# Modulation rows of the last stage: four broadcast loads a tile, or spread over the partitions by TensorE

## The chip, the cores and the metric

One core of a Trainium2 chip runs the whole kernel. The metric is the device time of one execution in microseconds (us); the median of several is given. Engines are named as in the profile: PE is TensorE, DVE is VectorE, ACT is ScalarE, POOL is GpSimd, SP is SyncE, which here only issues transfers.

## What is computed

One layer of a decoder for 1024 prompt tokens and 8 sequences of 8 sample tokens, width 1024, everything float32. From the reference, cut to what the last stage computes:

```python
mod = jax.nn.silu(c) @ w_ada + b_ada
shift1, scale1, gate1, shift2, scale2, gate2 = jnp.split(mod[:, None, :], 6, axis=-1)
...
mix = jnp.concatenate([hA.reshape(B, T, W_A), att.reshape(B, T, W_B)], axis=-1).astype(x.dtype) @ w_out
x = x + gate1 * mix
h2 = rmsnorm(x, norm2_g) * (1 + scale2) + shift2
x = x + gate2 * peer(h2, peer_wq, peer_keys, peer_u, peer_v)
```

The conditioning c is one vector for the prompt and one for each sample sequence, so gate1, scale2, shift2 and gate2 are the same row of 1024 values for all prompt tokens, and one of 8 rows for the samples. In peer every token has 8 heads; each takes the 16 best of 128 x 128 experts by two products with sub-keys, and each of these 128 picks needs the expert's rows of peer_u and peer_v: a dot product with h2, a gelu, a gate, and the row of peer_v scaled by it and summed.

## The kernel before

Four stages follow each other, with a barrier between them. The last one, stage3 (from L1098), takes tiles of 128 tokens: eight of the prompt, and a ninth, packed one with the 64 sample tokens, which fills 128 partitions by holding every sample token twice and takes 64 picks of each half. `each` (L1161) runs the tiles as a software pipeline: tile(i, n) does the picks of tile i and, between them, the search for tile n = i + 1 (output projection, gated residual, norm, queries, the best 16). A first call, tile(None, 0), is a prologue with a search and no picks, and the last, tile(8, None), has 64 picks and no search.

A pick c is a chain over all engines, counted by c in each engine's own loop. GpSimd gathers the 8 KB rows of 128 experts (1.05 MB) into a slot of a ring of six (L1265), as soon as TensorE has released the slot. VectorE multiplies with h2 and sums (L1632), ScalarE forms the weight and a diagonal matrix (L1452 to L1456), TensorE multiplies that with the second half of the rows into PSUM banks 0 and 1 (L1372) and releases the slot. Every engine works its queue strictly in order, so a step of the search that waits at pick c holds up all picks behind it on that engine. The places of the steps are constants (L1086): transposes of the mix rows at picks 1 and 2, the output projection at 6 to 13 (L1295, two of its sixteen products a pick, into banks 3 and 4), x1 = x + gate1 * projection on VectorE at 11 to 16 (L1492, L1495), square, Ln and Exp on ScalarE at 18 (L1399 to L1401), h2 at 21 and 23 (L1503, L1507), its transposes at 26 and 27, queries and their search from 30 to 97, places until 112, hand-over at 118 and at the end. Between the picks of the first seven tiles also run the steps of the samples' attention (`sample`), one every 8 picks from pick 24 on, with a load of 0.5 MB each.

SyncE issues for each tile, in this order (`tile`, L1201): when y of the tile before has landed in memory, mix, x1 and gate1 (into mod_a); when the mix rows have been transposed, gain2 into the mix buffer (L1221); when x1 is there, shift2 into mod_a (L1223) and the store of x1 to memory; when h2 is there and that store has landed, gate2 into mod_a (L1232) and x1 back; then the attention's loads; then the store of y. The modulation rows come from `mod_rows` (L1157): a part of the table in memory, with one row repeated for 128 partitions by a zero stride, or 8 rows each repeated 8 times. For the packed tile each load is made twice, once for each half of the partitions (`load`, L1182).

```python
def mod_rows(part, kind):
    at = scratch["mod"].ap()[:, part * D:(part + 1) * D]
    return at[0:1].broadcast_to((P, D)) if kind == "p" else bc(at[1:NC9], 1, DS)
```

Of the kernel before, what the change touches and what calls it, by code (L numbers as in the profile page):

```python
# [19 lines left out]
P = 128  # L20
# [1067 lines left out]
C_PLACE = 98  # L1088
C_EARLY = 118
# [8 lines left out]
def stage3(nc, block, sig, mem, psum, const, ins, outs, scratch):  # L1098
# [9 lines left out]
    mod_a = work.take(D)  # L1108
# [4 lines left out]
    hot = work.take(4 * TOPK, TOPK)  # L1113
# [24 lines left out]
    s_sq = s_probs[:, 4 * HD:5 * HD]  # L1138
    s_rows = ring[0:NS, 0].rearrange("p a n -> p (a n)")[:, 0:2 * W_B]
# [17 lines left out]
    def mod_rows(part, kind):  # L1157
        at = scratch["mod"].ap()[:, part * D:(part + 1) * D]
        return at[0:1].broadcast_to((P, D)) if kind == "p" else bc(at[1:NC9], 1, DS)
# [21 lines left out]
    def _(sp):  # L1181
# [19 lines left out]
        def tile(i, n):  # L1201
            if n is not None:
                r = out_rows(n)
                kind = "s" if packed(n) else "p"
# [8 lines left out]
                load(mod_a, mod_rows(2, kind), n, "gate1_in")  # L1213
                if i is None:
                    sp.dma_start(keys_t, ins["keys"]).then_inc(sig["keys_in"], 16)
# [11 lines left out]
            if i is not None:  # L1227
                r = out_rows(i)
                kind = "s" if packed(i) else "p"
# [41 lines left out]
    def _(pe):  # L1271
        ident = const["ident"]

        def search(n, c):

            if c in (C_TURN, C_TURN + 1):
# [88 lines left out]
        def tile(i, n):  # L1365
            for c in range(picks_of(i)):
                if i is not None:
# [19 lines left out]
    def _(act):  # L1387
# [91 lines left out]
    def _(dve):  # L1479
        v = nc.vector  # L1480

        def search(n, c, chain):
            R = slice(0, P)
            if C_X1 <= c < C_X1 + 6:
                half, phase = (0, c - C_X1) if c < C_X1 + 3 else (1, c - C_X1 - 4)
                cols = slice(half * 512, (half + 1) * 512)
                if phase == 0:
                    if half == 0:
                        dve.wait_ge(sig["gate1_in"], landed(n))
# [246 lines left out]
```

## Time and profile before

| what | value |
|---|---|
| runs shown, median (lowest to highest of 3) | 4336.72 us (4324.58 to 4340.13) |
| the profiled execution, its own time | 4328.58 us |
| its span | 4326.7 us |
| granted TensorE clock, mean | 0.936 of full speed |
| busy TensorE, VectorE, ScalarE, GpSimd | 80%, 56%, 34%, 28% |
| moved by the queue of the gathers | 1158.84 MB |
| moved by the hardware queue with the most traffic | 214.70 MB |

The last stage begins at about 1042 us, its first gather at 1169 us. Times in rows are from the start of the span. A product with a 512-column float32 operand stands in the profile as two matmul records. Tiles are counted by their picks: the first tile has the picks of prompt tile 0 and ends with the first store of y, and "the tile of the samples" is the eighth, with the search for the packed tile between its picks.

### The profile page before, as it was taken

Reading aid. Unit: us, or ns where it says so; the run is one execution under the profiler, and the core shown is the slowest. Engines: PE = TensorE matmul, PEld = TensorE weight load, DVE = VectorE, ACT = ScalarE, POOL = GpSimd, SP = SyncE. Lnnn points to the kernel's source line nnn. Section 1 sums busy time; section 2 is a strip of 40 time slices with the busy share of each in tenths; the row PEclk is TensorE's granted clock in tenths of the full one; section 3 lists DMA queues with packets and bytes.
Section 4 is the critical chain, followed back from the end, with each engine's and each line's share of the span. In section 5 each row is a group of like instructions: output and inputs, shape, how many; then the busy total and the mean of one; then the engine's idle time right before and its main releaser. Section 6 shows DMA issues by size and latency. Waiting matters only on the chain. (4 is left out here: it accounts for less than half of the span.)

```text
span 4326.7 us, 38747 instructions
## 1 busy us (share of the span) xinstructions
PE 3449.1 (80%) x12528; PEld 1779.3 (41%) x12528; DVE 2415.3 (56%) x5647; ACT 1488.5 (34%) x4287; POOL 1220.8 (28%) x1141
## 2 busy tenths in 40 slices
PE   4999994776588878878887887887788788778877
PEld 3666662454434334424433442443344244234322
DVE  0455551432757746655664665567467557647744
ACT  0244332333133333333333333333333333433333
POOL 0000002000043433333333333333334333333433
PEclk6899996888799999999999999999999999999999
DMA  7254448203299999999999999999999999999998
GB/s 286 89 198 162 153 148 283 82 8 142 103 409 401 406 367 407 374 384 401 372 406 366 399 374 385 403 375 397 377 382 398 376 390 400 380 358 392 394 376 369
DMA packets 202645, 1392.19 MB, mean 322 GB/s; under 512 B 25526, under 2 KB 26358, under 8 KB 57410
## 3 DMA queue, kind: packets, MB, share of 16 engines
q0 software_dynamic: 161760, 1158.84, 66.9%
q1 hardware_dynamic: 38666, 214.70, 14.0%
q10 hardware_dynamic: 2016, 16.16, 0.9%
q8 instruction: 100, 1.64, 0.2%
q14 instruction: 103, 0.84, 0.1%
HBM read 1362.56 MB, written 98.33 MB: 338 GB/s over the span
## 5 line engine op out<-in xcount | busy, mean ns | idle before, releaser
L1372 PE MATMUL psum<-mem 128*128 128x512 f32 x4352 | 2147.9, 624 | 579.9 <-ACT mem L1456 579.1
L1265 POOL DMA_INDIRECT mem<-in_experts,mem x1088 | 1189.7, 1093 | 2411.0 <-PE psum L1372 1888.2
L1632 DVE CUSTOM_DVE_ANT_0 mem<-mem 128x1024 f32<-128x1024 f32 x1088 | 1313.9, 1220 | 761.1 <-DMA mem<-in_experts,mem 752.1
L1372 PEld LDWEIGHTS psum<-mem 128*128 128x128 f32 x4352 | 780.8, 195 | 1598.4 <-ACT mem L1456 862.9
L1452 ACT ACTIVATE mem<-mem 128x1 f32<-128x1 f32 x1088 | 219.2, 201 | 1646.0 <-DVE mem L1632 1644.8
L1456 ACT ACTIVATE mem<-mem 128x128 f32<-128x128 f32 x1088 | 436.8, 401 | 35.6
L1313 PEld LDWEIGHTS psum<-mem 128*128 128x128 f32 x2304 | 304.0, 194 | 125.6 <-issue 124.5
L541 PE MATMUL psum<-mem 128*128 128x512 f32 (+3 forms) x864 | 339.6, 543 | 2.1 <-DVE mem L664 1.2
L1453 ACT ACTIVATE mem<-mem 128x1 f32<-128x1 f32 x1088 | 320.2, 294 | 35.4
L1313 PE MATMUL psum<-mem 128*128 128x128 f32 x2304 | 306.0, 278 | 0.7 <-ACT mem L1396 0.7
L541 PEld LDWEIGHTS psum<-mem 128*128 128x128 f32 (+1 forms) x864 | 149.0, 190 | 163.5 <-issue 161.9
L1513 DVE COPY mem<-psum 128x128 f32<-128x128 f32 x144 | 41.9, 291 | 296.7 <-PE psum L1322 296.7
L443 POOL DMA_DIRECT2D qkv_rows<-mem x9 | 5.1, 563 | 568.9 <-DVE mem L787 520.2
L1561 DVE MAX8 mem<-mem 128x8 f32<-128x128 f32 (+1 forms) x432 | 146.2, 338 | 12.6
L572 PE MATMUL psum<-mem 128*128 128x128 f32 (+1 forms) x1152 | 149.0, 296 | 0.0
L572 PEld LDWEIGHTS psum<-mem 128*128 128x128 f32 x1152 | 146.1, 211 | 1.0 <-issue 0.2
L1562 DVE FIND_INDEX8 mem<-mem 128x8 uint32<-128x128 f32 (+1 forms) x432 | 142.9, 331 | 0.0
L1295 PE MATMUL psum<-mem 128*128 128x512 f32 x288 | 137.2, 603 | 7.0 <-DMA mem<-in_w_out 7.0
L1407 ACT ACTIVATE mem<-psum 128x128 f32<-128x128 f32 x144 | 40.2, 279 | 276.7 <-PE psum L1313 276.7
L1052 DVE CUSTOM_DVE_ANT_0 mem<-psum,mem 128x128 f32<-128x128 f32 (+7 forms) x64 | 48.3, 755 | 126.0 <-PE psum L943 125.7
L995 ACT ACTIVATE mem<-mem 128x128 f32<-128x128 f32 (+7 forms) x64 | 49.6, 775 | 191.7 <-DVE mem L1063 191.4
L943 PE MATMUL psum<-mem 64*128 64x512 f32 (+3 forms) x192 | 86.0, 562 | 26.2 <-ACT mem L987 26.2
(261 smaller groups left out, 2316.5 us busy)
## 6 DMA issues: line engine op xcount, KB each, us to landing
out_k_s<-in_cache_k SPq DMA_DIRECT2D x8, 4080.0 KB, 17.6
out_v_s<-in_cache_v SPq DMA_DIRECT2D x8, 4080.0 KB, 29.8
mem<-in_w_ada SPq DMA_DIRECT2D x24, 1024.0 KB, 12.2
mem<-in_keys_t SPq DMA_DIRECT2D x40, 512.0 KB, 8.4
mem<-in_vals SPq DMA_DIRECT2D x40, 512.0 KB, 8.2
mem<-mod_rows SPq DMA_DIRECT2D x34, 512.0 KB
mem<-in_experts,mem POOLq DMA_INDIRECT x1088, 9.8
mem<-in_w_in ACTq DMA_DIRECT2D x8, 1796.0 KB, 30.5
```

Of the source, the lines that this page charges most:

```text
L541: mm = nc.tensor.matmul(psum[0:rows, bank, at:at + n], h_t[:, k, 0:rows], w_in[:, k, col:col + n], start=k == 0, stop=k == KD - 1)
L572: mm = nc.tensor.matmul(psum[:, c // 4, c % 4 * P:c % 4 * P + rows], w_in[:, k, O_QK + c * P:O_QK + (c + 1) * P], h_t[:, k, 0:rows], start ...
L1265: pool.indirect_dma_start(out=ring[:, s].rearrange("p a n -> p (a n)"), out_offset=None, in_=ins["experts"][:, :], in_offset=bass.Indirect ...
L1295: mm = nc.tensor.matmul(psum[:, 3 + half], turned[:, k], w_out[:, k, half * 512:(half + 1) * 512], start=k == 0, stop=k == KD - 1)
L1313: mm = nc.tensor.matmul(psum[:, 5, j % 4 * P:j % 4 * P + P], w_q[:, k, j * NKEY:(j + 1) * NKEY], turned[:, k], start=k == 0, stop=k == KD - 1)
L1372: mm = nc.tensor.matmul(psum[:, half], diag[:, c % 4], ring[:, c % N_SLOTS, 1, half * 512:(half + 1) * 512], start=c == 0, stop=c == picks ...
L1452: chain.link(a.activation(weight[:, c:c + 1], dots[:, c:c + 1], ACT.Gelu))
L1453: chain.link(a.activation(weight[:, c:c + 1], weight[:, c:c + 1], ACT.Copy, scale=gate[:, c:c + 1]))
L1456: a.activation(diag[:, c % 4], spread, ACT.Copy, scale=weight[:, c:c + 1]).then_inc(sig["diag"], 1)
L1561: chain.link(v.max(values[:, at:at + 8], src))
L1562: chain.step(v.max_index(places[:, at:at + 8], values[:, at:at + 8], src))
L1632: v.tensor_tensor_reduce(row, row, h2, 1.0, 0.0, ALU.mult, ALU.add, dots[:, c:c + 1]).then_inc(sig["dots"], 1)
```

## The change

The four parts of the table (gate1, shift2, gain2, gate2), nine rows each, are loaded once, in the prologue, into one buffer `mod_rows`, each part at a multiple of 32 partitions; the rest of the buffer is zero. Where a part is needed, TensorE multiplies a matrix that has a one in the row of the part for every output partition (one column of the identity, repeated by a zero stride, for a prompt tile; four small matrices built once by VectorE for the packed tile) with the buffer, in two halves of 512 columns, into PSUM banks 2 and 5 or 3 and 4. gate1 is copied from there to a buffer `gated` by ScalarE; the other three are read by VectorE from PSUM. The buffer of `hot` is shared with `gated`.

```diff
@@ stage3
+C_GATE1, C_GAIN2, C_GATE2 = 5, 18, 5
...
-    mod_a = work.take(D)
+    gated = work.take(D)
+    hot = gated.rearrange("p (a b) -> p a b", a=4 * TOPK)
...
-    hot = work.take(4 * TOPK, TOPK)
+    mod_rows = work.take(D)
...
+    seq_pick = s_probs[:, 0:4 * P].rearrange("p (a n) -> p a n", a=4)
...
+    MOD_PARTS = {"gate1": 2, "shift2": 3, "gain2": 4, "gate2": 5}
+    MOD_PLACE = {name: 32 * k for k, name in enumerate(MOD_PARTS)}
+
+    def picker(name, i):
+
+        at = MOD_PLACE[name]
+        if i == NT:
+            return seq_pick[:, list(MOD_PARTS).index(name)]
+        return const["ident"][:, at:at + 1].broadcast_to((P, P))
@@ sync, tile
-                load(mod_a, mod_rows(2, kind), n, "gate1_in")
                 if i is None:
+                    sp.wait_ge(sig["mod_fill"], 1)
+                    for name, part in MOD_PARTS.items():
+                        sp.dma_start(mod_rows[MOD_PLACE[name]:MOD_PLACE[name] + NC9], scratch["mod"].ap()[:, part * D:(part + 1) * D]).then_inc(sig["mod_in"], 16)
                     sp.dma_start(keys_t, ins["keys"]).then_inc(sig["keys_in"], 16)
...
-                sp.wait_ge(sig["turned_ps"], 4 * n + 2)
-                load(mix, mod_rows(4, kind), n, "gain2_in")
                 sp.wait_ge(sig["x1"], n + 1)
-                load(mod_a, mod_rows(3, kind), n, "shift2_in")
                 sp.dma_start(scratch["x1"].ap()[rows_at(n), :], x1[0:r]).then_inc(sig["x1_out"], 16)
...
-                sp.dma_start(mod_a[0:r], mod_rows(5, kind)).then_inc(sig["gate2_in"], 16)
@@ tensor
+        def spread(name, i, banks):
+
+            for half in range(2):
+                mm = nc.tensor.matmul(psum[:, banks[half]], picker(name, i), mod_rows[:, half * 512:(half + 1) * 512], start=True, stop=True)
+            mm.then_inc(sig[name], 1)
+
         def search(n, c):
 
+            if c == C_GATE1:
+                if packed(n):
+                    pe.wait_ge(sig["seq_pick"], 2 * len(MOD_PARTS))
+                if n == 0:
+                    pe.wait_ge(sig["mod_in"], 16 * len(MOD_PARTS))
+                pe.wait_ge(sig["turned"], 4 * n + 2)
+                spread("gate1", n, (2, 5))
+            if c == C_GAIN2:
+                pe.wait_ge(sig["x1"], n + 1)
+                spread("gain2", n, (3, 4))
+            if c == C_GAIN2 + 1:
+                spread("shift2", n, (2, 5))
...
+                    if n >= 2:
+                        pe.wait_ge(sig["y"], n - 1)
...
+                    if c == picks_of(i) - C_GATE2:
+                        if n is not None:
+                            pe.wait_ge(sig["found"], 2 * HEADS * (n + 1))
+                        elif i:
+                            pe.wait_ge(sig["y"], i)
+                        spread("gate2", i, (3, 4))
@@ scalar, search
+            if c in (C_GATE1 + 2, C_GATE1 + 3):
+                half = c - C_GATE1 - 2
+                if half == 0:
+                    act.wait_ge(sig["gate1"], n + 1)
+                    if n:
+                        act.wait_ge(sig["idx_next"], n)
+                a.activation(gated[:, half * 512:(half + 1) * 512], psum[:, (2, 5)[half]], ACT.Copy).then_inc(sig["gate1_in"], 1)
@@ vector, search
-                    chain.step(v.tensor_tensor(mod_a[R, cols], psum[R, 3 + half], mod_a[R, cols], ALU.mult))
+                    chain.step(v.tensor_tensor(gated[R, cols], psum[R, 3 + half], gated[R, cols], ALU.mult))
...
-                chain.step(v.scalar_tensor_tensor(out=h2_next[R], in0=x1[R], scalar=rs[R], in1=mix[R], op0=ALU.mult, op1=ALU.mult))
+                dve.wait_ge(sig["gain2"], n + 1)
+                chain.step(v.scalar_tensor_tensor(out=h2_next[R], in0=x1[R], scalar=rs[R], in1=psum[R, 3:5].rearrange("p a n -> p (a n)"), op0=ALU.mult, op1=ALU.mult))
...
-                v.tensor_tensor(h2_next[R], h2_next[R], mod_a[R], ALU.add).then_inc(sig["h2"], 1)
+                for half in range(2):
+                    cols = slice(half * 512, (half + 1) * 512)
+                    op = v.tensor_tensor(h2_next[R, cols], h2_next[R, cols], psum[R, (2, 5)[half]], ALU.add)
...
+        def sequence_picks():
+
+            dve.wait_ge(sig["s_rs"], PAIRS)
+            for k, name in enumerate(MOD_PARTS):
+                at = MOD_PLACE[name] + 1
+                for copy in range(2):
+                    dst = seq_pick[:, k, copy * NS:(copy + 1) * NS].rearrange("p (b s) -> p b s", b=DB)
+                    v.tensor_copy(dst, bc(const["ident"][:, at:at + DB], 2, DS)).then_inc(sig["seq_pick"], 1)
...
+                if c == 0 and n is not None and packed(n):
+                    sequence_picks()
...
-                chain.link(v.tensor_tensor(mix[0:r], mix[0:r], mod_a[0:r], ALU.mult))
+                chain.link(v.tensor_tensor(mix[0:r], mix[0:r], psum[0:r, 3:5].rearrange("p a n -> p (a n)"), ALU.mult))
...
+        v.memset(mod_rows, 0.0).then_inc(sig["mod_fill"], 1)
```

## Rows read from the trace of the kernel before

**Rows 1.** The page: GB/s in 40 equal slices of the span, and a DMA issue
```profile
GB/s 286 89 198 162 153 148 283 82 8 142 103 409 401 406 367 407 374 384 401 372 406 366 399 374 385 403 375 397 377 382 398 376 390 400 380 358 392 394 376 369
...
mem<-mod_rows SPq DMA_DIRECT2D x34, 512.0 KB
```

**Rows 2.** Timeline, quiet stretch of the third tile: start, length, engine, line [idle before <-releaser]
```profile
2264.65 0.94 POOL L1265 DMA_INDIRECT mem<-in_experts,mem  x1 [1.56 <-PE psum L1372]
...
2264.89 1.98 PE L1372 MATMUL psum<-mem 128*128 128x512 f32 x4 [0.51 <-ACT mem L1456]
...
2267.14 0.94 POOL L1265 DMA_INDIRECT mem<-in_experts,mem  x1 [1.55 <-PE psum L1372]
...
2275.07 1.23 DVE L1632 CUSTOM_DVE_ANT_0 mem<-mem 128x1024 f32<-128x1024 f32 x1 [1.26 <-DMA mem<-in_experts,mem]
```

**Rows 3.** Timeline, the first gather of the stage and its use
```profile
1169.31 1.03 POOL L1265 DMA_INDIRECT mem<-in_experts,mem  x1 [464.33 <-DVE mem L1575]
...
1175.03 1.22 DVE L1632 CUSTOM_DVE_ANT_0 mem<-mem 128x1024 f32<-128x1024 f32 x1 [5.67 <-DMA mem<-in_experts,mem]
```

**Rows 4.** Windows, fourth tile: stretch, length, busy PE PEld DVE ACT POOL (x), PEclk, DMA share, GB/s
```profile
2335.50:2343.50 8.00, 8.00 (x20) 3.51 (x19) 3.18 (x5) 1.15 (x4) 3.01 (x3) 1.00 0.92 335
2343.50:2351.50 8.00, 5.37 (x13) 2.09 (x11) 2.98 (x7) 7.18 (x13) 4.74 (x5) 1.00 0.97 309
2351.50:2365.50 14.00, 12.26 (x24) 5.04 (x25) 9.34 (x13) 5.57 (x20) 5.35 (x5) 0.88 1.01 425
```

**Rows 5.** Timeline of TensorE, start of the fourth tile
```profile
2302.89 1.11 PE L1285 MATMUL psum<-mem 128*128 128x128 f32 x4 [9.00 <-DMA mem<-mix_rows]
...
2314.37 1.88 PE L1295 MATMUL psum<-mem 128*128 128x512 f32 x4
...
2340.12 8.75 PE L1372 MATMUL psum<-mem 128*128 128x512 f32 x20
2352.53 8.83 PE L1372 MATMUL psum<-mem 128*128 128x512 f32 x16 [3.67 <-ACT mem L1456]
```

**Rows 6.** Timeline of SyncE's queue, the first and the last but one store of y
```profile
1534.38 0.34 SPq L1244 DMA_DIRECT2D out_y<-mem  x1
...
4149.10 0.34 SPq L1244 DMA_DIRECT2D out_y<-mem  x1
```

**Rows 7.** Timeline of the fourth tile, the load of shift2
```profile
2342.78 0.32 SPq L1187 DMA_DIRECT2D mem<-mod_rows  x1
```

**Rows 8.** Timeline of the fourth tile, issue of pick 20 and use of pick 23
```profile
2342.27 1.29 POOL L1265 DMA_INDIRECT mem<-in_experts,mem  x1 [2.50 <-PE psum L1372]
...
2359.38 1.23 DVE L1632 CUSTOM_DVE_ANT_0 mem<-mem 128x1024 f32<-128x1024 f32 x1 [1.25 <-DMA mem<-in_experts,mem]
```

**Rows 9.** Timeline of the prologue, before any gather
```profile
1058.10 16.67 PE L1295 MATMUL psum<-mem 128*128 128x512 f32 x32 [7.00 <-DMA mem<-in_w_out]
...
1068.05 0.69 DVE L1492 TENSOR_TENSOR mem<-psum,mem 128x512 f32<-128x512 f32 x1 [22.78 <-PE psum L1295]
...
1080.33 0.20 ACT L1401 ACTIVATE mem<-mem 128x1 f32<-128x1 f32 x1
1084.82 1.28 DVE L1503 SCALAR_TENSOR_TENSOR mem<-mem 128x1024 f32<-128x1024 f32 x1 [8.59 <-DMA mem<-mod_rows]
```

**Rows 10.** Timeline of the samples' tile by engine, and a window of the last tile
```profile
3801.26 1.12 PE L1285 MATMUL psum<-mem 128*128 128x128 f32 x4 [11.86 <-DMA mem<-mix_rows]
...
3821.19 3.49 PE L1372 MATMUL psum<-mem 128*128 128x512 f32 x4 [3.54 <-ACT mem L1456]
...
3843.71 8.75 PE L1372 MATMUL psum<-mem 128*128 128x512 f32 x20
...
3845.86 1.29 POOL L1265 DMA_INDIRECT mem<-in_experts,mem  x1 [2.50 <-PE psum L1372]
...
3865.40 1.23 DVE L1632 CUSTOM_DVE_ANT_0 mem<-mem 128x1024 f32<-128x1024 f32 x1 [1.27 <-DMA mem<-in_experts,mem]
...
4154.00:4166.00 12.00, 5.74 (x11) 1.70 (x9) 2.99 (x6) 2.61 (x9) 3.36 (x3) 0.92 1.02 321
```

More of the change, by code:

```diff
@@ L1155, in rows_at @@
         return slice(SEQ, NTOK) if i == NT else slice(i * P, (i + 1) * P)
-    def mod_rows(part, kind):
-        at = scratch["mod"].ap()[:, part * D:(part + 1) * D]
-        return at[0:1].broadcast_to((P, D)) if kind == "p" else bc(at[1:NC9], 1, DS)
+    MOD_PARTS = {"gate1": 2, "shift2": 3, "gain2": 4, "gate2": 5}
[5 more added lines that the diff above has]
+        return const["ident"][:, at:at + 1].broadcast_to((P, P))
     def each(tile):
@@ L1203, in tile @@
                 r = out_rows(n)
-                kind = "s" if packed(n) else "p"
                 if i is not None:
@@ L1228, in tile @@
                 r = out_rows(i)
-                kind = "s" if packed(i) else "p"
                 if n is None:
                     sp.wait_ge(sig["y"], i)
-                sp.dma_start(mod_a[0:r], mod_rows(5, kind)).then_inc(sig["gate2_in"], 16)
                 sp.dma_start(x1[0:r], scratch["x1"].ap()[rows_at(i), :]).then_inc(sig["x1_back"], 16)
@@ L1488, in search @@
                     if half == 0:
-                        dve.wait_ge(sig["gate1_in"], landed(n))
+                        dve.wait_ge(sig["gate1_in"], 2 * n + 2)
                         dve.wait_ge(sig["x1_in"], landed(n))
                     dve.wait_ge(sig["mixed_ps"], 2 * n + half + 1)
-                    chain.step(v.tensor_tensor(mod_a[R, cols], psum[R, 3 + half], mod_a[R, cols], ALU.mult))
+                    chain.step(v.tensor_tensor(gated[R, cols], psum[R, 3 + half], gated[R, cols], ALU.mult))
                 if phase == 1:
                     chain.wait()
-                    op = v.tensor_tensor(x1[R, cols], x1[R, cols], mod_a[R, cols], ALU.add)
+                    op = v.tensor_tensor(x1[R, cols], x1[R, cols], gated[R, cols], ALU.add)
                     if half == 1:
@@ L1501, in search @@
                 dve.wait_ge(sig["rms2"], n + 1)
-                dve.wait_ge(sig["gain2_in"], landed(n))
-                chain.step(v.scalar_tensor_tensor(out=h2_next[R], in0=x1[R], scalar=rs[R], in1=mix[R], op0=ALU.mult, op1=ALU.mult))
+                dve.wait_ge(sig["gain2"], n + 1)
+                chain.step(v.scalar_tensor_tensor(out=h2_next[R], in0=x1[R], scalar=rs[R], in1=psum[R, 3:5].rearrange("p a n -> p (a n)"), op0=ALU.mult, op1=ALU.mult))
             if c == C_H2 + 2:
-                dve.wait_ge(sig["shift2_in"], landed(n))
+                dve.wait_ge(sig["shift2"], n + 1)
                 chain.wait()
-                v.tensor_tensor(h2_next[R], h2_next[R], mod_a[R], ALU.add).then_inc(sig["h2"], 1)
+                for half in range(2):
+                    cols = slice(half * 512, (half + 1) * 512)
+                    op = v.tensor_tensor(h2_next[R, cols], h2_next[R, cols], psum[R, (2, 5)[half]], ALU.add)
+                    if half:
+                        op.then_inc(sig["h2"], 1)
+                    else:
+                        chain.step(op)
             j, phase = divmod(c - C_Q - 4, 4)
@@ L1650, in tile @@
                 dve.wait_ge(sig["acc_read"], 2 * i + 2)
-                dve.wait_ge(sig["gate2_in"], 16 * (i + 1))
+                dve.wait_ge(sig["gate2"], i + 1)
                 dve.wait_ge(sig["x1_back"], 16 * (i + 1))
-                chain.link(v.tensor_tensor(mix[0:r], mix[0:r], mod_a[0:r], ALU.mult))
+                chain.link(v.tensor_tensor(mix[0:r], mix[0:r], psum[0:r, 3:5].rearrange("p a n -> p (a n)"), ALU.mult))
                 v.tensor_tensor(mix[0:r], mix[0:r], x1[0:r], ALU.add).then_inc(sig["y"], 1)
+        v.memset(mod_rows, 0.0).then_inc(sig["mod_fill"], 1)
         v.memset(dots, 0.0).then_inc(sig["summed"], PICKS)
```

## The prediction

> **What bounds the kernel now.** I read the page's slices first: from about slice 11 on the core moves 358 to 409 GB/s a slice [rows 1]. So the last stage, the only one that the change touches apart from its preparation, is fed by transfers. How full they are a quiet stretch shows: gathers are issued every 2.49 us there (2264.65, then 2267.14), each brings 1.05 MB, and that is 421 GB/s; the gather issued at 2264.65 is taken up by VectorE at 2275.07, after a wait of 1.26 us for it [rows 2]. A gather into empty queues is taken up 5.72 us after its issue (1169.31 to 1175.03) [rows 3]. So 10.4 us in the quiet stretch is mostly queueing: the engines of the DMA are the bound, and a release of a ring slot may come up to 4.7 us later before it costs anything.
>
> That isn't so in the whole tile. Stretches of the fourth tile [rows 4] show a part at its start in which TensorE is busy for 8.00 of 8.00 us while the rate falls to 335 GB/s, then 309 GB/s with TensorE at 5.37 of 8, and only then 425 GB/s. The timeline of TensorE gives the reason [rows 5]. It waits 9.00 us for the mix rows (the store of y must land before they are loaded), starts at 2302.89 with a backlog, and from 2314.37 to 2340.12 alternates between picks and two matmuls of the output projection: 15 groups of two 512-column products in 25.75 us, 1.717 us each (each product stands as two records). Here each pick takes 3.43 us instead of 2.49, and TensorE is the bound. After pick 18 it waits 3.67 us for ScalarE, which computes the root mean square between picks 18 and 19. Then transfers bound again, up to the tile's end. A tile lasts (4149.10-1534.38)/7 = 373.5 us [rows 6], 128 x 2.49 = 319 of them for the gathers alone.
>
> **What goes.** 34 issues of up to 524 KB [rows 1], four a tile.
> - gate1 and gain2 of the seven ordinary tiles move while TensorE has its backlog; the gathers that they delay are picks 8 to 13, ready before TensorE comes to them. The mix rows go ahead of them on the same queue and land no earlier. I cost both at nothing; with the backlog gone they would be worth 2.5 us (2 x 0.524 MB at 421 GB/s), the other bound.
> - shift2 is issued at 2342.78, just ahead of the store of x1 [rows 7], as transfers become the bound. Pick 20 is issued at 2342.27 and pick 23 is taken up at 2359.38 [rows 8]. Without anything slow this would be 2342.27 + 5.72 + 3 x 2.49 + 1.25 (store of x1 at the full rate) = 2356.7. The 2.7 us left are this load: more than the 1.25 us of its bytes, which fits the 309 GB/s. It all lies on the path. Bounds 1.25 and 4.
> - gate2 goes in a saturated stretch: 1.25 us, on the path (bounds 0 and 2.7).
>
> **What comes, in an ordinary tile.** Four spreads, each two products of 512 columns: 1.72 us at full clock. No row shows weights read from one repeated column; the near row is the projection's, 1.72, and the far one the same at half clock, 3.4.
> - gate1 stands at pick 5, ahead of the projection, in the TensorE-bound part: +1.72. ScalarE's two copies wait for it (taken at VectorE's 0.69 us for the same shape [rows 9]); ScalarE is picks ahead of TensorE here, so pick 8, queued behind them, isn't late: nothing; if ScalarE were the late one, at most 1.4.
> - gain2, after pick 18, waits for x1, long there, and falls into the 3.67 us that TensorE waits: nothing (bound 1.72). It may also keep the clock up. After that wait the next four picks took 8.83 us, not 6.9 [rows 5], and the granted clock of the stretch was 0.88 [rows 4]. The wait becomes about 1.9 us.
> - shift2, after pick 19: the release of slots for picks 26 to 28 comes 1.72 us later. Picks 20 to 25, queued by then, are 6 x 2.49 us of transfers, a release becomes a landing 5.72 us later, and if the clock stays up the picks after 19 gain more than 1 us of the 1.72 back. By this count releases keep 0.5 to 2 us ahead of the point at which the queue runs empty. Nothing; bound +1.72.
> - gate2, after pick 123: TensorE has 0.51 us idle in each pick and 0.77 beyond its 1.72 of work [rows 2, 5], so picks 124 and 125 are late and 126, which the next tile waits for, is not. Nothing; bound +1.2. TensorE's waits for found and y, with all picks queued behind them, are on counts that were reached picks before.
> - VectorE reads gain and gates from PSUM. A 512-column operation with one PSUM operand takes 0.69 us, one of 1024 columns without 1.28 [rows 9]; shift2 becomes two halves: +0.1 us, under VectorE's slack. Its wait on y of the tile before: done.
> - SyncE loses a wait and three issues in the search, one behind it; the store of x1 goes out a little earlier, and what is queued behind it waits for h2 anyway: nothing.
>
> Sum: 1.72 - 2.7 - 1.25 = -2.2 us a tile, seven times: -15.6.
>
> **The tile of the samples** (search for tile 8 under the picks of tile 7) loads all in two halves of 64 partitions. From the landing of the mix rows to pick 14 takes 3843.71-3801.26 = 42.45 us against 2340.12-2302.89 = 37.23 [rows 5, 10]: 5.2 us more, of which 3.54 are a wait for a gather that came late behind gate1 and gain2. That goes: -5.2, and +1.72 for gate1. From the issue of pick 20 to the use of pick 23 it is 3865.40-3845.86 = 19.5 us; without shift2 5.72+7.47+0.6 = 13.8: -5.7. gate2: -1.25. Eight small copies (picker columns) stand ahead of VectorE's first pick, some 1.3 us while 6 gathers are queued: nothing. Together 1.72-5.2-5.7-1.25 = -10.4; if the halves of mix and x1, which stay, are what is slow, -4. The Trainium skill (SBUF — State Buffer, Door 1: The DMA port swizzle) says that a transfer to partitions 0 to 63 reaches only 8 of the 16 ports, with 196 GB/s measured. By that page the halves of mix and x1 stay slow too, and as an estimate the six halves that go (1.6 MB) are worth 8 us, the tile -7.5 and the total about -24.5. By that rule, the trace agrees so far that this tile alone is slow here.
>
> **The last tile** loses a half load of gate2, beside its x1 rows, in a stretch at 321 GB/s against 421 [rows 10]: 12 x (1-321/421) = 2.9 us lost for two halves, -1.4 for one.
>
> **The prologue.** Before, VectorE waited for gain2, queued behind w_q, until 1084.82, while rs was there at 1080.53: 4.3 us for gain2 alone [rows 9]. Now gate1's spread stands ahead of the projection that starts at 1058.10 [rows 9], and waits for four loads of nine rows behind w_out and x1: 1.25 us for x1 and 0.35 for their 0.15 MB at 421 GB/s, some 2 us later in all, and 1.72 us more of TensorE: +3.8. gain2 is then spread by the time of rs. +3.8 - 4.3 + 0.1: 0, bounds -4 and +5.
>
> Total: -15.6 - 10.4 - 1.4 + 0 = -27.4. The profiled execution took 4328.58 us, 1.9 more than its span, and would take 4301. It lies 8.1 below the median of the runs shown, so I forecast 4336.7 - 27.4 = 4309.
>
> **Rivals.**
> - Slower: the ring's round trip is the bound, not the transfers. Then late releases are never made good, all four spreads count (6.9 us a tile, 55 in eight) and loads that ran beside it return only the 5.2 of the samples' tile: +50, 4387. For it: GpSimd always waits for TensorE's release. Against: 10.4 us against 5.7 [rows 2, 3]. It decides when a release comes over 4.7 us late in the quiet part, or over 0.5 us late after pick 19. Chance 0.13.
> - Little: the slow stretch after pick 19 belongs to the starved ring or the store of x1, and shift2 is worth its bytes: 1.72-1.25-1.25 = -0.8 a tile, -4 in the samples' tile: about -10, 4327. For it: the rate is down at 335 already before shift2 is issued. Against: the 2.7 us worked out above. Chance 0.22.
> - Much: all four loads return their time, and the spreads hide (gate1 in a gap, TensorE being less on the slow clock): 2.5+2.7+1.25 = 6.5 a tile, 5.2+5.7+1.25 = 12.2 in the samples' tile: -59, 4278. Against: 8.00 of 8.00 us busy. Chance 0.10.
>
> **Numbers.** The forecast has 0.55; its own range, from 1.7 us either way in each of eight tiles, is 4295 to 4323. A difference under 0.5% (21.7 us) is about what can't be told from none. Of the 0.55 three quarters lie beyond it: faster 0.41 + 0.10 = 0.51; same 0.14 + 0.22 + 0.01 = 0.37; slower 0.12. The range leaves out the slow rival and half of the largest gain: 4284 to 4336.
>
> **What would show it.** Right: the stretch after pick 18 rises from 309 GB/s to over 380; TensorE's wait before pick 19 shrinks to about 2 us; the part from the mix rows to pick 14 is 39.0 us, and in the samples' tile about the same, with no wait at pick 8; tiles last 371 us. Wrong: if pick 23 is still used 17 us after the issue of pick 20, the store of x1 was the slow one; if picks 26 to 28 find an idle DMA, the spread of shift2 costs; if the spreads' products take over 0.86 us each, repeated-column weights are slow.

## The result, and the profile after

The changed kernel takes 4318.72 us (median of 16 runs, 4309.19 to 4333.91), the kernel before 4333.72 (16 runs beside it). The ratio is 0.9972, with an interval of 95% from 0.9963 to 0.9981: 12.1 us less (0.0028 x 4334), between 8.2 and 16.0 by the interval; the two medians lie 15.0 apart. The forecast had 27.4 less. The direction is right, but about half of the gain is missing. That the time lies inside the range says less than it seems: the forecast was counted from 4336.7, the median of three runs, and the sixteen have 4333.7.

From here on "less" and "more" are (ratio - 1) x 4334 us, and an interval 0.001 wide either way is 4.3 us. Beside it stands, where it helps, the time from the first to the last store of y in one profiled execution, so without the prologue and the first tile: 2788.8 us before. It is a rough figure: two profiled executions of one kernel, the one without any of the four loads, gave 2757.6 and 2768.3. Spans of two profiles are not compared, as the stage doesn't begin at the same time in them (its first load is issued at 1044.73 before and at 1047.50 after).

The page of the changed kernel, with span, engines and the hardware queue that carried the modulation rows:

```profile
span 4320.1 us, 39053 instructions
...
PE 3501.9 (81%) x12672; PEld 1814.6 (42%) x12672; DVE 2416.0 (56%) x5665; ACT 1495.1 (35%) x4305; POOL 1228.4 (28%) x1141
...
q1 hardware_dynamic: 33626, 196.23, 12.8%
```

The queue moved 214.70 MB before, so 18.5 MB are gone. The stores of y in SyncE's queue show what came of it; they are the end of the first, the seventh, the eighth (samples') and the last tile:

```profile
1536.70 0.34 SPq L1249 DMA_DIRECT2D out_y<-mem  x1
...
3782.94 0.35 SPq L1249 DMA_DIRECT2D out_y<-mem  x1
...
4145.46 0.35 SPq L1249 DMA_DIRECT2D out_y<-mem  x1
...
4316.74 0.49 SPq L1249 DMA_DIRECT2D out_y<-mem  x1
```

An ordinary tile takes (3782.94-1536.70)/6 = 374.4 us. Before it took (3781.84-1534.38)/6 = 374.6: not 2.2 us less, as forecast, but 0.2. The samples' tile takes 362.5 where 367.3 stood: 4.8 less of 10.4. The last takes 171.3 where 174.1 stood: 2.8 less of 1.4. The ordinary tiles are the least sure of these, as the same two executions of one kernel differ by 2.0 us in them (371.3 and 373.3); in the tile of the samples they differ by 1.0, in the last by 0.4.

The timeline of TensorE at the start of the fourth tile, in answer to [rows 5]:

```profile
2303.01 1.11 PE L1308 MATMUL psum<-mem 128*128 128x128 f32 x4 [9.02 <-DMA mem<-mix_rows]
...
2312.97 1.88 PE L1282 MATMUL psum<-mem 128*128 128x512 f32 x4
2314.68 1.88 PE L1397 MATMUL psum<-mem 128*128 128x512 f32 x4
...
2342.15 8.75 PE L1397 MATMUL psum<-mem 128*128 128x512 f32 x20
2350.73 1.88 PE L1282 MATMUL psum<-mem 128*128 128x512 f32 x4
2354.56 1.98 PE L1397 MATMUL psum<-mem 128*128 128x512 f32 x4 [1.95 <-ACT mem L1494]
2356.38 1.88 PE L1282 MATMUL psum<-mem 128*128 128x512 f32 x4
```

L1282 is a spread. gate1's is at 2312.97 and the next work starts 1.71 us later, so its products, read from one repeated column, cost 0.86 us each like any others. From the mix rows to pick 14 it takes 2342.15-2303.01 = 39.14 us (forecast 39.0), and the wait ahead of pick 19 is 1.95 us (forecast 1.9). In the tile of the samples the same part takes 39.32 us (3803.59 to 3842.91), with no wait at pick 8, as forecast. The windows over the part that was slow before, in answer to [rows 4], begin at the same distance from the start of the tile:

```profile
2335.40:2343.40 8.00, 8.00 (x20) 3.50 (x19) 2.12 (x4) 0.90 (x3) 1.87 (x2) 1.00 0.94 314
2343.40:2351.40 8.00, 8.00 (x20) 3.61 (x19) 4.82 (x9) 5.98 (x14) 5.25 (x5) 1.00 0.93 347
2351.40:2365.40 14.00, 11.89 (x28) 4.74 (x26) 8.56 (x13) 7.64 (x22) 5.05 (x5) 1.00 1.01 413
```

The second was to rise from 309 to over 380 GB/s and reaches 347. TensorE is now busy for 8.00 of 8.00 us in it, where 5.37 stood: its backlog reaches further. Up to pick 20, whose gather is issued at 2344.30, it releases a slot every 3.43 us only, which is 306 GB/s of gathers. So I read this window as limited by how fast gathers are asked for, and the DMA share of 0.93, where a full stretch has 1.01, agrees.

The gain was to be found behind pick 20, and the fifth tile shows where it goes. TensorE, GpSimd (issues of picks 20, 25 and 26), VectorE (use of picks 23, 25 and 26) and SyncE (the load that brings x1 back), from the timeline of each:

```profile
2729.28 3.36 PE L1397 MATMUL psum<-mem 128*128 128x512 f32 x4 [1.95 <-ACT mem L1494]
2732.43 2.25 PE L1282 MATMUL psum<-mem 128*128 128x512 f32 x4
2734.52 7.03 PE L1397 MATMUL psum<-mem 128*128 128x512 f32 x16
...
2719.03 1.30 POOL L1270 DMA_INDIRECT mem<-in_experts,mem  x1 [2.50 <-PE psum L1397]
...
2732.91 1.38 POOL L1270 DMA_INDIRECT mem<-in_experts,mem  x1 [6.09 <-PE psum L1397]
2736.67 0.94 POOL L1270 DMA_INDIRECT mem<-in_experts,mem  x1 [2.38 <-PE psum L1397]
...
2734.73 1.22 DVE L1687 CUSTOM_DVE_ANT_0 mem<-mem 128x1024 f32<-128x1024 f32 x1 [1.23 <-DMA mem<-in_experts,mem]
...
2741.05 1.23 DVE L1687 CUSTOM_DVE_ANT_0 mem<-mem 128x1024 f32<-128x1024 f32 x1 [2.61 <-DMA mem<-in_experts,mem]
...
2745.71 1.22 DVE L1687 CUSTOM_DVE_ANT_0 mem<-mem 128x1024 f32<-128x1024 f32 x1 [1.50 <-DMA mem<-in_experts,mem]
...
2737.18 0.32 SPq L1238 DMA_DIRECT2D mem<-x_rows  x1
```

Pick 23 is used 2734.73-2719.03 = 15.7 us after the issue of pick 20, 1.4 less than in [rows 8]. But the slot of pick 26 is released by pick 20, whose products stand behind pick 19 (3.36 us, as it began on a slow clock) and shift2's spread (2.25). Pick 26 is issued 17.6 us after pick 20, used 26.7 us after it, and the gain is gone. Over the seven ordinary tiles it is the same in the mean: pick 26 is used 25.6 us after the issue of pick 20, where the kernel before had 25.5, though pick 23 came 1.6 us earlier (15.8 against 17.4). The windows of this tile show the hole:

```profile
2729.28:2735.28 6.00, 6.00 (x10) 2.60 (x11) 4.21 (x6) 2.54 (x9) 1.38 (x1) 0.72 1.01 425
2735.28:2741.28 6.00, 6.00 (x15) 2.66 (x14) 3.33 (x7) 1.80 (x6) 2.81 (x3) 1.00 0.91 313
```

In the first the granted clock is 0.72 of full, a mixture of 1.2 and 2.4 GHz. In the second the queue of transfers runs short: 0.91 and 313 GB/s where a full one moves 425.

This is close to what the prediction named as proof against it, that picks 26 to 28 find an idle DMA: it is short of work, though not idle. Two causes are open, the spread's own 1.72 us and the clock, and so is how much each load was worth. The theories of the experiments turn on these.

### The profile page after: what moved, and what is told of

It reads as the page before. It is cut to its first block and busy times, and to the rows that moved or that the text cites. A ratio compares the mean times of both kernels' runs of the same rounds, so it can differ in the third digit from the quotient of the medians.

```text
span 4320.1 us, 39053 instructions
## 1 busy us (share of the span) xinstructions
PE 3501.9 (81%) x12672; PEld 1814.6 (42%) x12672; DVE 2416.0 (56%) x5665; ACT 1495.1 (35%) x4305; POOL 1228.4 (28%) x1141
## 5 line engine op out<-in xcount | busy, mean ns | idle before, releaser
L1605 DVE MAX8 mem<-mem 128x8 f32<-128x128 f32 (+1 forms) x432 | 146.2, 338 | 12.6
```

The costliest lines, as they stand in the source:

```text
L1605: chain.link(v.max(values[:, at:at + 8], src))
```

## The experiments

Every kernel below ran in 5 to 12 timed runs (the change in 16) beside the kernel before. The first column says what was edited.

| edit | ratio (95%) | against before | first to last store of y |
|---|---|---|---|
| the change | 0.9972 (0.9963-0.9981) | -12.1 | 2780.0 |
| before, no load of shift2 | 0.9989 (0.9977-1.0) | -4.8 | 2784.9 |
| before, no loads of gate1 and gain2 | 0.9985 (0.9971-0.9998) | -6.5 | 2784.5 |
| before, no load of gate2 | 0.9964 (0.9951-0.9976) | -15.6 | 2789.1 |
| before, none of the four | 0.9939 (0.9924-0.9954) | -26.4 | 2757.6 |
| the same again | 0.9947 (0.9935-0.9960) | -23.0 | 2768.3 |
| before, filled wait | 1.0001 (0.9992-1.0009) | +0.4 | 2788.8 |
| before, filled wait, no load of shift2 | 0.9959 (0.9947-0.9972) | -17.8 | 2778.1 |
| before, filled wait, none of the four | 0.9916 (0.9899-0.9933) | -36.4 | 2758.5 |
| the same again | 0.9931 (0.9918-0.9945) | -29.9 | 2764.8 |
| before, two products behind pick 5 | 1.003 (1.0019-1.004) | +13.0 | 2805.9 |
| before, no load of gate2, two products at its spread's place | 0.9964 (0.9953-0.9976) | -15.6 | 2777.5 |
| the change, shift2's spread behind pick 18 | 0.9943 (0.9928-0.9959) | -24.7 | 2765.3 |
| the change, wait behind pick 18 filled | 0.9964 (0.9950-0.9978) | -15.6 | 2768.7 |
| the change, gate1's spread at pick 1 | 0.9936 (0.9918-0.9954) | -27.7 | 2763.6 |
| the change, both spreads moved | 0.9924 (0.9907-0.9941) | -32.9 | 2756.7 |

The last column is of one execution each, and the same kernel's two figures lie up to 10.7 us apart in it. The profiled execution without gate2's load (4331.6 us of span) lies above the median of its runs, 4323.75; that figure of it is no guide at all.

**The loads, taken away.** In the kernel before, a load and VectorE's wait for it stay for tile 0 alone; later tiles use the rows that are in the buffer.

```diff
                 sp.wait_ge(sig["x1"], n + 1)
-                load(mod_a, mod_rows(3, kind), n, "shift2_in")
+                if n == 0:
+                    load(mod_a, mod_rows(3, kind), n, "shift2_in")
...
-                dve.wait_ge(sig["shift2_in"], landed(n))
+                if n == 0:
+                    dve.wait_ge(sig["shift2_in"], landed(n))
```

gate1 and gain2 are treated in the same way; gate2's load and wait go altogether. Without all four:

> The kernel before, with the four modulation loads left out in every tile but the first (gate2's in all), so later tiles use rows that are in the buffers already: no spread, no load. It gives the gross worth of the loads. Theory A (the loads were worth about what I forecast and the spreads take more than I forecast): 2.7 + 1.25 us in seven tiles, 10 to 12 in the samples' tile, 1.4 in the last: 38 to 41 us faster than before, 4293 to 4296. Theory B (the loads return little more than their bytes, shift2's 1.25 to 1.5 us, and the spreads take little): 18 us in seven tiles, 6 to 9 in the samples' tile, 1.4: 25 to 29 us faster, 4305 to 4309. If all four loads count in full (2.5 us more a tile): 55 faster.

Without shift2's:

> The kernel before without shift2's load alone, in tiles 1 to 8. A: 2.7 us in seven tiles and 5 in the samples' tile: 24 us faster than before, and pick 23 is used 14.4 us after the issue of pick 20. B: 1.25 to 1.5 us a tile and 3 to 4.5 there: 12 to 15 us faster, pick 23 used 15.5 to 16 us after the issue of pick 20, as in the changed kernel.

Without gate2's:

> The kernel before without gate2's load alone, in all tiles. My term: 1.25 us in each of seven tiles and in the samples' tile, 1.4 in the last: 11 us faster than before, ratio about 0.9973. If gate2's load lay in slack of the transfers: within 3 us.

Without gate1's and gain2's:

> The kernel before without the loads of gate1 and gain2 in tiles 1 to 8. By my forecast they cost nothing in the seven ordinary tiles and the 3.5 to 5.2 us of the samples' tile: about 4 to 5 us faster, 0.999. All four loads gone gave 26 us, shift2 alone 4 to 5; if the parts add up and gate2 is worth its 11, 10 to 11 us are left for these two (0.9975), 0.8 us a tile; then they were not covered.

Measured: 26.4 us for all four (23.0 the second time), and 4.8 + 6.5 + 15.6 = 26.9 for the parts, so they add up, though each carries 4 to 6 us of interval. Theory B has it for the whole. gate2's load is worth my term or a little more, those of gate1 and gain2 about their share of the samples' tile (the interval, 0.9 to 12.6 us, doesn't rule out some cost in the others). In that tile, without them, TensorE goes from the mix rows (3803.17) to pick 14 (3840.49) in 37.32 us, where [rows 10] gave 42.45. The surprise is shift2's: 4.8 us where I had 24.6, and less than either theory gave. Yet pick 23 is used earlier, as the fifth tile without that load shows (TensorE's records for picks 19 on, the issues of picks 20, 25 and 26, and the uses of picks 23 and 26):

```profile
2725.17 12.23 PE L1373 MATMUL psum<-mem 128*128 128x512 f32 x21 [3.67 <-ACT mem L1457]
...
2714.91 1.29 POOL L1266 DMA_INDIRECT mem<-in_experts,mem  x1 [2.50 <-PE psum L1373]
...
2729.22 1.11 POOL L1266 DMA_INDIRECT mem<-in_experts,mem  x1 [6.51 <-PE psum L1373]
2732.09 1.89 POOL L1266 DMA_INDIRECT mem<-in_experts,mem  x1 [1.75 <-PE psum L1373]
...
2730.80 1.23 DVE L1634 CUSTOM_DVE_ANT_0 mem<-mem 128x1024 f32<-128x1024 f32 x1 [1.26 <-DMA mem<-in_experts,mem]
...
2742.30 1.23 DVE L1634 CUSTOM_DVE_ANT_0 mem<-mem 128x1024 f32<-128x1024 f32 x1 [2.68 <-DMA mem<-in_experts,mem]
```

Pick 23 comes 15.9 us after the issue of pick 20, then pick 26 at 27.4. No spread is in this kernel. After its wait of 3.67 us TensorE took 12.23 us for five picks and a quarter, and its windows say why:

```profile
2725.17:2731.17 6.00, 6.00 (x7) 2.53 (x8) 4.04 (x6) 2.53 (x9) 1.11 (x1) 0.50 1.01 425
2731.17:2737.17 6.00, 6.00 (x15) 2.67 (x14) 3.23 (x5) 1.80 (x6) 3.85 (x3) 1.00 0.84 270
```

The clock is at 0.50 (1.2 GHz) throughout the first six microseconds, and in the next six the transfers are down to 270 GB/s.

The eight tiles of this one kernel sort themselves by that clock. TensorE waits 3.67 us in each. Over the six microseconds after the wait the granted clock is 1.00 in two tiles, and pick 26 is issued 14.2 us after pick 20; it is 0.72 in four, and pick 26 is issued after 15.9; it is 0.50 and 0.53 in the last two, and pick 26 is issued after 17.2 and 17.0.

**The wait, filled.** That led to theory R: once shift2's load is gone, TensorE's late releases after its wait take its place. Four products into banks that nothing reads then fill the wait:

```diff
+            if c == C_SQ:
+                pe.wait_ge(sig["x1"], n + 1)
+                for half in (0, 1, 0, 1):
+                    nc.tensor.matmul(psum[:, 3 + half], ident[:, 0:P], w_out[:, 0, half * 512:(half + 1) * 512], start=True, stop=True)
```

With all loads in place:

> The kernel before with all its loads, and with four products of 512 columns (an identity with a part of w_out, into two PSUM banks that nothing reads then) behind pick 18, in the 3.67 us that TensorE waits there for ScalarE. They keep it from idling, so its clock should stay up over picks 19 to 23. If transfers are what bounds this stretch as long as shift2 is loaded: the time stays within 4 us of before, and pick 26 is still used 25.2 us after the issue of pick 20. If the late releases after the wait bound it in the kernel before as well: about 1 to 2 us a tile, 8 to 16 us faster.

Without shift2's load:

> The kernel before with the same four products behind pick 18 and without shift2's load in tiles 1 to 8. Theory R (without the load, TensorE's late releases after its wait take its place as the bound, which is why leaving out the load alone gave only 4 to 5 us): now pick 23 is used 15.5 us after the issue of pick 20 and pick 26 23.5 us after it in every tile, and the total falls by 1.3 to 1.7 us a tile and about 4 in the samples' tile: 13 to 16 us faster than before, 0.9965, so 9 to 11 faster than without the load alone. Theory S (the load costs little because the transfers have slack there): the same as without the load alone, 4 to 5 us faster, 0.999.

Measured: 1.0001 and 0.9959. Filling alone gives nothing (within 4 us), taking the load away alone gives 4.8 us, both together 17.8. That is theory R: two things bound the same place, and each hides what the other is worth. With the load in place the filled wait has pick 26 issued 14.3 us after pick 20 in the mean of the ordinary tiles, where the kernel before has 16.1, and yet it is used after 25.2 where 25.5 stood: the transfers hold it back. The fifth tile with the wait filled and without the load (rows of the timeline, and behind them its windows):

```profile
2714.16 3.60 PE L1302 MATMUL psum<-mem 128*128 128x512 f32 x8
2717.99 5.62 PE L1377 MATMUL psum<-mem 128*128 128x512 f32 x12 [0.23 <-ACT mem L1461]
...
2707.73 1.29 POOL L1266 DMA_INDIRECT mem<-in_experts,mem  x1 [2.50 <-PE psum L1377]
...
2721.97 1.86 POOL L1266 DMA_INDIRECT mem<-in_experts,mem  x1 [0.59 <-PE psum L1377]
...
2732.41 1.23 DVE L1638 CUSTOM_DVE_ANT_0 mem<-mem 128x1024 f32<-128x1024 f32 x1 [0.42 <-DMA mem<-in_experts,mem]
```

```profile
2717.99:2723.99 6.00, 5.62 (x12) 2.11 (x12) 3.67 (x5) 2.66 (x9) 2.99 (x2) 1.00 1.01 426
2723.99:2729.99 6.00, 4.90 (x10) 1.84 (x11) 4.33 (x6) 1.82 (x7) 3.00 (x3) 1.00 1.02 423
```

The clock is 1.00, pick 26 is issued 14.2 us after pick 20 and used 24.7 us after it, and the transfers stay at 423 to 426 GB/s. The Trainium skill (TensorE: Matmul & The Clock Gate, HAM oscillation — how this bites in real kernels) describes the pattern: work that waits for its data again and again starts each time on the halved clock. By that rule, the trace agrees here (0.50 after a wait of 3.67 us, 1.00 with the wait filled in all eight tiles), though not after every wait: two of the eight waits of 3.67 us without shift2's load left the clock at 1.00, and the changed kernel's wait of 1.95 us left it at 1.00 in its fourth tile and brought it to 0.72 in its fifth.

Without any of the four loads, wait filled, and once more side by side on one chip:

> The kernel before without any of the four loads (tiles 1 to 8), with four filling products behind pick 18: no spread, no load, no idle wait. Without loads alone it was 0.9939 (26 us). Theory R (the clock after the wait, not the transfers, bounds picks 19 to 26 once shift2's load is gone): 10 to 13 us more, 0.991. Theory S: 0.994. Whatever comes out here, less the changed kernel's 12 us, is what gate1's spread, shift2's spread and gate2's spread cost together.

> The kernel before without the four loads (the first experiment once more), beside the same with filling products on one chip, since their ratios came from different sets of runs: 0.9939.

> Without the four loads and with four filling products behind pick 18, once more, beside the one without. If the clock after the wait bounds picks 19 to 26 there too: 0.9915, clearly below the other. If the first comparison was scatter (the profiled stages of the two were 2757.6 and 2758.5 us from first to last store of y): both 0.993, intervals on each other.

Filling gave 10.0 us the first time and 6.9 the second (4307.04 against 4302.01 in medians). The intervals overlap each time and the times from first to last store of y differ by -0.9 and 3.5 us. In the traces pick 26 is used 0.8 and 1.0 us a tile earlier with the wait filled, 6 and 8 us in eight tiles. So theory R is favoured here, at some 7 to 10 us, but not settled by the times.

**gate1's spread.** As a cost by itself, in the kernel before (tiles 1 to 8):

```diff
+            if c == C_OUT - 1 and n:
+                pe.wait_ge(sig["turned"], 4 * n + 2)
+                for half in range(2):
+                    nc.tensor.matmul(psum[:, (2, 5)[half]], ident[:, 0:P], w_out[:, 0, half * 512:(half + 1) * 512], start=True, stop=True)
```

> The kernel before, all loads in place, with two more 512-column products behind pick 5, where gate1's spread stands in the changed kernel, in tiles 1 to 8. My term was +1.72 us a tile, so 14 us slower than before, ratio 1.003. If the transfers make it good later in the tile: within 3 us.

Measured: 1.003, 13.0 us more, against 8 x 1.72 = 13.8. A microsecond put on TensorE in this stretch is not made good later. Taken out of it, in the changed kernel, the spread goes ahead of the wait for the mix rows, and ScalarE's two copies of it go along:

```diff
-            if c == C_GATE1:
+            if c == (C_GATE1 if n == 0 else C_TURN):
...
+                else:
+                    pe.wait_ge(sig["found"], 2 * HEADS * n)
+                    if n >= 2:
+                        pe.wait_ge(sig["y"], n - 1)
+                    spread("gate1", n, (3, 4))
```

> The changed kernel with gate1's spread moved in tiles 1 to 8 from pick 5 to pick 1, ahead of TensorE's 9 us wait for the mix rows. If the 1.72 us that it costs in the stretch bound by TensorE reach the tile's end: 1.7 us a tile, 14 us in all, about 0.993 to 0.994 of the kernel before. If the queue behind makes them good later in the tile anyway: pick 20 is issued 1.7 us earlier, but the tiles keep their length, and the total stays within 3 us of the changed kernel.

Measured: 0.9936, which is 15.6 us below the changed kernel, with intervals that don't touch. Not all of it need be the spread's 13.8. In the profiled execution the clock after TensorE's wait was down (0.72) in one tile where the changed kernel had five, so pick 26 was issued 16.0 us after pick 20 in seven tiles; how much of the 15.6 that makes was not tried.

**gate2's spread,** as two products in the kernel without gate2's load:

```diff
                     mm.then_inc(sig["summed"], 1)
+                    if c == picks_of(i) - 5:
+                        if n is not None:
+                            pe.wait_ge(sig["found"], 2 * HEADS * (n + 1))
+                        for half in range(2):
+                            nc.tensor.matmul(psum[:, 3 + half], ident[:, 0:P], w_out[:, 0, half * 512:(half + 1) * 512], start=True, stop=True)
```

> The kernel before without gate2's load, with two 512-column products behind the fifth pick from the end of each tile, where gate2's spread stands. My forecast has these products at nothing: then it is as without the load alone, 0.9964, 16 us faster than before. If they cost their bound of 1.2 us a tile: 10 us less, 0.9985.

Measured: 0.9964 with them and without. They cost nothing that the runs show, and the bound of 1.2 us a tile (0.9985) lies outside the interval.

**shift2's spread** in the changed kernel, behind pick 18 and not 19:

```diff
                 spread("gain2", n, (3, 4))
-            if c == C_GAIN2 + 1:
                 spread("shift2", n, (2, 5))
```

> The changed kernel with shift2's spread moved from behind pick 19 to behind pick 18, next to gain2's, where TensorE still waits 1.95 us for ScalarE. A (shift2's spread behind pick 19, with the picks that follow it, makes the releases for picks 26 to 28 late): pick 26 is used about 1.7 to 2 us earlier in a tile, 14 to 16 us in all, about 0.996 of the changed kernel, 0.993 of the kernel before. B (the spread is covered by queued transfers, as I forecast): the tiles keep their length within 0.3 us, total within 3 us of the changed kernel.

Measured: 0.9943, 12.6 us below the changed kernel, with intervals that don't touch. Both spreads now stand in the wait, so this edit takes away the spread's 1.72 us and fills the wait at once. The last edit parts the two: the spread stays behind pick 19, and two products that nothing reads stand behind gain2's.

```diff
                 spread("gain2", n, (3, 4))
+                for half in range(2):
+                    nc.tensor.matmul(psum[:, (2, 5)[half]], const["ident"][:, 0:P], w_out[:, 0, half * 512:(half + 1) * 512], start=True, stop=True)
```

> The changed kernel with shift2's spread left behind pick 19, and two filling products behind gain2's spread at pick 18, so that TensorE waits 0.2 us there and not 1.95. It parts the two causes in the changed kernel. If the half clock after the wait makes the releases late: as with the spread moved ahead, ratio 0.994, pick 26 used 24.2 us after the issue of pick 20. If the 1.72 us of the spread itself between the products of picks 19 and 20 do: no gain, 0.997, pick 26 used 25.5 to 26 after it. Half and half: 0.9955.

Measured: 0.9964, so 3.5 us of the 12.6, and with the interval anything from none to 10. The times alone don't part the two causes. Issues follow more exactly. From the issue of pick 20 to that of pick 26, over the eight tiles with a search between their picks:

| kernel | issue of pick 26 after that of pick 20 | use of pick 26 after that issue, mean |
|---|---|---|
| the change | 15.9 or 16.0 in three tiles, 17.6 in five | 25.6 |
| wait filled, spread behind pick 19 | 15.9 to 16.0 in all | 24.9 |
| spread moved behind pick 18 | 14.2 in all | 24.1 |

In the changed kernel the three tiles are those with a clock of 1.00 after the wait, the five those with 0.72. By the issue of pick 26 the spread's place costs 1.72 us in every tile, its own length, and the clock 1.05 in the mean (five times 1.7). By its use the two come to 0.8 and 0.7 us a tile, about equal; together 1.5, or 12 us in eight tiles, where the runs gave 12.6. Both are real; how the 12.6 divide stays open. In the fifth tile with the wait filled, the issues of picks 20 and 26 and the windows after the wait:

```profile
2713.97 1.30 POOL L1270 DMA_INDIRECT mem<-in_experts,mem  x1 [2.49 <-PE psum L1399]
...
2729.93 1.30 POOL L1270 DMA_INDIRECT mem<-in_experts,mem  x1 [2.49 <-PE psum L1399]
```

```profile
2724.24:2730.24 6.00, 6.00 (x14) 2.76 (x15) 4.67 (x6) 2.54 (x9) 1.25 (x2) 1.00 1.02 425
2730.24:2736.24 6.00, 6.00 (x15) 2.47 (x13) 3.85 (x8) 2.53 (x9) 4.01 (x4) 1.00 0.98 401
```

The clock is 1.00 now and the hole smaller, 401 GB/s against 313, but it is still there.

**Both moves together:**

> The changed kernel with both moves: shift2's spread behind pick 18, gate1's at pick 1 in tiles 1 to 8. The moves alone gave 0.9943 and 0.9936 of the kernel before, against 0.9972 of the changed kernel. If they lie in different parts of the tile and add up: 12 + 15 = 27 us below the changed kernel, ratio 0.991, about 4296. If the second finds the bound gone over to something else: 0.993 to 0.994, no better than one alone.

Measured: 0.9924 (4302.27 us in the median), 32.9 us below before and 20.8 below the changed kernel. The two moves by themselves gave 12.6 and 15.6; their sum, 28.2, lies at the edge of the interval, and the other expectation, 0.993, inside it, so whether they add up in full isn't shown. It comes close to the kernel with no loads and no spreads (36.4 and 29.9 less), which is about all that the loads could give: both spreads then stand where they cost little. The best of the kernels that compute the whole layer are this one and the one with gate1's spread alone moved; their intervals lie on each other.

## Why the prediction was right in part

Point by point, each forecast term over the whole kernel against what a run gave:

| term | forecast | measured |
|---|---|---|
| gate1's spread | +1.72 in eight tiles, +13.8 | +13.0 |
| gate1's and gain2's loads | 0, and -5.2 in the samples' tile | -6.5 |
| gate2's load | -11.4 | -15.6 |
| gate2's spread | 0 | 0 |
| shift2's load | -24.6 | -17.8 with TensorE on time, -4.8 as the kernel stood |
| shift2's spread | 0 | 12.6 come back when it and the wait are dealt with |
| prologue | 0 | about 0, see below |

The forecast column adds up to -27.4. The measured one, with 17.8 for shift2's load and 12.6 for its spread, gives -14.3, where the changed kernel has -12.1: the terms leave nothing over that the intervals don't cover.

- **Right:** which part TensorE bounds and that a product there costs its full length; that the loads of gate1 and gain2 were covered but for the samples' tile (without them the ordinary tiles took 374.6 us as before, the samples' 363.5); that gate2's spread is free. The interval of its load, 10.4 to 21.2, takes in the 11.4; in the last tile that load was worth 2.8 us, not 1.4 (171.3 where 174.1 stood).
- **The step that failed** is that of shift2's spread: "releases keep 0.5 to 2 us ahead of the point at which the queue runs empty. Nothing". The slack was not there: the spread's 1.72 us came through in the issue of pick 26 in every tile, and with the clock cost 12.6 us in all. Three numbers of the count were off. It counted a release as a landing 5.72 us later, the time into empty queues [rows 3]. With other gathers still in flight it is more: in the changed kernel's fifth tile pick 25 is used 8.1 us after its issue and pick 26 9.0 (2732.91 to 2741.05, 2736.67 to 2745.71). It had picks 20 to 25 as queued; pick 25's own gather waits for the release by pick 19, behind the wait, and is issued 12.5 us after pick 20 at best, 13.9 in this tile. And it had more than 1 us back from a clock that stays up: the wait of 1.95 us left it at 1.00 in three tiles only and at 0.72 in five, so that pick 26 is issued 17.0 us after pick 20 in the mean, where the kernel before has 16.0. As an estimate of the deadline: pick 23 is used 15.7 after the issue of pick 20, so pick 26 could be at 15.7 + 3 x 2.49 = 23.2, and with 9 us ahead of that has to be issued by 14.2. That is just when it is issued with the spread moved; with the spread behind pick 19 it is 15.9 or 17.6. The estimate is no proof: with the spread moved pick 26 is used at 24.1 in the mean, and the load that brings back x1 (0.5 MB, issued at 2737.18 here) is on its way beside these gathers and has a part in their 8 to 9 us. The time of a landing by itself was not varied.
- **Mis-sized:** shift2's load. The 2.7 us a tile were read from the use of pick 23 alone, in one tile and against a sum with the same 5.72. In the mean of the seven ordinary tiles the kernel before uses pick 23 17.4 us after the issue of pick 20, the same without the load after 15.6: 1.8 us are the load's, not 2.7. With the samples' tile (19.5 against 14.0) that is an estimate of 18 us in all, and 17.8 were measured once TensorE was on time. As the kernel stood even these weren't to be had: the next release was due right behind, and in the kernel before the load had covered it. In the samples' tile pick 23 came 15.0 us after the issue of pick 20 (3845.07 to 3860.09) where [rows 10] had 19.5, and then picks 25 to 27 waited 2.85, 2.98 and 1.75 us for their gathers.
- **The rival "little"** is nearest in what the change gave (its about 10 us less, against 12.1 measured and 27.4 forecast; in time 4318.7 lies halfway between its 4327 and the forecast's 4309, for the 3 us between the medians of the kernel before). Its ground was only half right: it had the starved ring behind pick 19, yet held that spread free too. The slower rival's mechanism, late releases never made good, is what acts behind pick 19, and of the terms that I had at nothing only there. My bound of +1.72 a tile for shift2's spread would have been near (12.6 us in eight tiles are 1.6, the clock's part with them), and the rival's point of decision, "over 0.5 us late after pick 19", was passed.
- **The prologue:** VectorE's h2 begins at 1087.24 where [rows 9] had 1084.82, but the mix rows' load that opens the stage was issued 2.8 us later in this trace (1047.50 against 1044.73).
- **The samples' tile:** mine was -10.4. The estimate with the 196 GB/s that the Trainium skill (SBUF — State Buffer, Door 1: The DMA port swizzle) gives for 64 partitions was -7.5. Measured were -4.8: the start gained 3.1 us (42.45 became 39.32), the use of pick 23 another 4.5, and the late picks 25 to 27 took part of it back. With shift2's spread moved the tile takes 358.0 us, 9.3 less than before, and lies between the two; the rule can't be told from my reckoning by this tile.

## What to carry to other kernels

A stall that a profile shows behind a transfer is worth the distance to the next limit, not its own length: before counting a removed load in full, look for the next release or wait due at the same place, and try the removal with and without it. Work put on an engine "in its slack" belongs into a wait that the trace shows, ahead of the first item that others wait for; here one pick's distance, 18 or 19, was worth 12.6 us, as the work then also filled the wait. To say by when a slot has to be released, take the time from issue to use in the queue as it is then filled, not in an empty one.

## What the runs showed of the hardware

- After the same wait of 3.67 us of TensorE, in eight tiles of one run, the granted clock over the next six microseconds was 1.00, 0.72 or about 0.5. With four products in the wait it was 1.00 in all. The issue of pick 26 takes three values for it: 14.2, 15.9 and some 17 us after that of pick 20.
- These filling products, 27.4 us of TensorE in eight tiles at 3.43 us each, cost nothing that could be measured in the kernel before (1.0001, 0.9992 to 1.0009) and gain 13 us where a load is gone.
- A gather of 1.05 MB is used 5.72 us after its issue when nothing is in flight [rows 3], and 8.1 and 9.0 us after it in the changed kernel's fifth tile, with two gathers ahead of each and the load of x1 beside them in part.
- Weights read from one column repeated by a zero stride cost a product nothing: 1.71 us for two of 512 columns, as with ordinary weights.
